# The down projection as Strassen products of 19-block quarters, with 256 moving columns

## The edit

The first 76 blocks of the down projection are computed by Strassen's seven products. They are taken in two groups of 38 blocks; cut into quarters, an operand of the activations is 19 blocks by 512 tokens, and one of the weights 19 blocks by 256 columns, for each of eight column groups of 512. So there are 16 pairs (two groups of blocks by eight column groups), each of seven products, each of four token tiles by 19 matmuls with 256 moving columns. The five sums of activations are made by VectorE at the start of each group and stay in SBUF. Of a pair's five sums of weights VectorE makes three and GpSimd two. VectorE adds the products from PSUM into four float32 quarters in SBUF; they go to the scratch tensor `fscr`, and in the second group they are loaded back from it, added to, and stored again. The final pass now has ten blocks instead of eight, and all of its 4096 columns of partial sums come from `fscr` (before: 3584). The scratch tensor `ascr` is laid out so that a quarter of it is contiguous in each partition. The diff, cut to its core:

```diff
 TOT = 212800
 NREG = 4
 NQ = NFB - NREG
-JL = NFB - 8
-CHUNK0 = [(32, 6), (38, 6), (44, 6), (50, 6), (56, 6), (62, 6), (68, 4), (0, 6), (6, 6), (12, 6), (18, 6), (24, 6), (30, 2),
-          (72, 6)]
-CHUNK1 = CHUNK0[7:13] + CHUNK0[:7] + CHUNK0[13:]
-NCH = 14
+DM = 19
+NG = 2
+NP2 = 8 * NG
...
-    w_fo = din("w_fo", [8, 128, NFB * 512])
+    w_fo = din("w_fo", [NG, 8, 2, 2, 128, DM * 256])
+    w_ft = din("w_ft", [8, 128, TL * 512])
...
+    AOP = [A(i * DM * 1024, DM * 512, BF16) for i in range(7)]
+    ASLOT = [{"M5": 0, "M3": 5, "M2": 1, "M4": 6, "M1": 2, "M6": 3, "M7": 4},
+             {"M5": 1, "M3": 0, "M2": 3, "M4": 2, "M1": 4, "M6": 6, "M7": 5}]
+    RAW = {"11": "M3", "22": "M4", "21": "M6", "12": "M7"}
+    BQ = {"21": A(133 * 1024, DM * 256, BF16), "22": A(144 * 1024, DM * 256, BF16),
+          "12": A(144 * 1024 + DM * 512, DM * 256, BF16), "11": A(144 * 1024 + 2 * DM * 512, DM * 256, BF16)}
+    BT = A(MB + 19456, DM * 256, BF16)
+    CQ = [A(MB + 4096 * i, 1024) for i in range(4)]
...
+    DORD = ("M5", "M3", "M2", "M4", "M1", "M6", "M7")
+    ADDS = {"M5": (("12", 1), ("11", -1)), "M3": (("12", 1), ("22", 1)), "M2": (("21", 1), ("22", -1)),
+            "M4": (("21", 1), ("11", 1)), "M1": (("11", 1), ("22", 1)), "M6": (("22", 1),), "M7": (("11", 1),)}
+    AFTER = {("M3", "12"): "M5", ("M2", "22"): "M3", ("M4", "21"): "M2", ("M4", "11"): "M5", ("M1", "11"): "M4",
+             ("M1", "22"): "M2", ("M6", "22"): "M1", ("M7", "11"): "M1"}
+    ENDS = {"12": "M3", "21": "M4", "22": "M6", "11": "M7"}
+    CPOS = [{"11": 0, "12": 1, "21": 2, "22": 3}]
+    for _ in range(1, NP2):
+        CPOS.append({"11": CPOS[-1]["12"], "12": CPOS[-1]["21"], "21": CPOS[-1]["11"], "22": 3})
+
+    def down_bank(P, n):
+        return 2 * ((7 * P + DORD.index(n)) % 4)
+
+    def f_quad(P, q):
+        r, s = int(q[0]) - 1, int(q[1]) - 1
+        c0 = P % 8 * 512 + s * 256
+        return fscr[r * 512:(r + 1) * 512, c0:c0 + 256].rearrange("(t p) n -> p t n", p=128)
+
+    def c_quad(P, q):
+        return CQ[CPOS[P][q]]
+
+    def down_b(n):
+        return {"M5": BQ["22"], "M2": BQ["11"], "M3": BT, "M4": BT, "M1": BQ["22"], "M6": BQ["12"], "M7": BQ["21"]}[n]
+
+    def down_pe(e, P, n):
+        g = P // 8
+        i = 7 * P + DORD.index(n)
+        if n == "M5":
+            e.wait_ge(bq_in["22"].sem, bq_in["22"][P])
+        elif n == "M2":
+            e.wait_ge(bq_in["11"].sem, bq_in["11"][P])
+        elif n in ("M6", "M7"):
+            e.wait_ge(s2_p.sem, s2_p["b", n, P])
+        else:
+            e.wait_ge(s2_d.sem, s2_d["b", n, P])
+        if P % 8 == 0:
+            if n == "M3":
+                e.wait_ge(aq_in["11"].sem, 32 + 16 * g)
+            elif n == "M4":
+                e.wait_ge(aq_in["22"].sem, 32 + 16 * g)
+            else:
+                e.wait_ge(s2_d.sem, s2_d["a", n, g])
+        if i < 4:
+            e.wait_ge(q_d.sem, q_d["act21", NQ - 1])
+        else:
+            e.wait_ge(f2_d.sem, f2_d["ev", (i - 4) // 7, DORD[(i - 4) % 7]])
+        a, b, bank = aop(g, n), down_b(n), down_bank(P, n)
         ins = None
+        for t in range(4):
+            for k in range(DM):
+                ins = e.matmul(PS[bank + t // 2][:, t % 2 * 256:(t % 2 + 1) * 256],
+                               lhsT=a[:, k * 512 + t * 128:k * 512 + (t + 1) * 128],
+                               rhs=b[:, k * 256:(k + 1) * 256], start=(k == 0), stop=(k == DM - 1))
+            if t == 1:
+                ins.then_inc(f2_pe.sem, f2_pe.mark((n, P, 0)))
+        ins.then_inc(f2_pe.sem, f2_pe.mark((n, P, 1), (n, P)))
...
     def ffn2_pe(e):
+        for P in range(NP2):
+            for n in DORD:
+                down_pe(e, P, n)
...
+    def act_load(e, g, q):
+        h, k0 = int(q[0]) - 1, g * 2 * DM + (int(q[1]) - 1) * DM
+        for b in range(4):
+            e.wait_ge(as_out[b].sem, as_out[b][max(j for j in range(2 * DM * (g + 1)) if act_slot(j) == b)])
+        e.dma_start(out=aop(g, RAW[q]).rearrange("p (k n) -> p k n", n=512), in_=ascr[h, :, k0:k0 + DM, :]).then_inc(
+            aq_in[q].sem, aq_in[q].step)
+
...
     def ffn2_act(e):
+        for q, n in (("12", "M2"), ("11", "M6"), ("22", "M7"), ("21", "M4")):
+            e.wait_ge(q_pe.sem, q_pe[n, NQ - 1])
+            act_load(e, 0, q)
+        for q, n in (("11", "M5"), ("12", "M3"), ("21", "M4"), ("22", "M1")):
+            e.wait_ge(f2_pe.sem, f2_pe[n, 7])
+            act_load(e, 1, q)
...
+    def down_evict(e, P, n):
+        for q, sign in ADDS[n]:
+            c = c_quad(P, q)
+            begins = (n, q) not in AFTER
+            if begins and P >= 8:
+                e.wait_ge(c_in[CPOS[P][q]].sem, c_in[CPOS[P][q]][P])
+            elif begins and P > 0:
+                e.wait_ge(c_out[CPOS[P][q]].sem, 16 * P)
+            elif not begins:
+                e.wait_ge(f2_d.sem, f2_d["ev", P, AFTER[n, q]])
+            for b in range(2):
+                e.wait_ge(f2_pe.sem, f2_pe[n, P, b])
+                ps, cc = PS[down_bank(P, n) + b][:, :], c[:, b * 512:(b + 1) * 512]
+                if begins and P < 8:
+                    ins = e.tensor_scalar(out=cc, in0=ps, scalar1=float(sign), scalar2=None, op0=ALU.mult)
+                elif sign > 0:
+                    ins = e.tensor_tensor(out=cc, in0=ps, in1=cc, op=ALU.add)
+                else:
+                    ins = e.tensor_tensor(out=cc, in0=cc, in1=ps, op=ALU.subtract)
+                ins.then_inc(f2_d.sem, f2_d.mark(("ev", P, n)))
+
+    def down_bsum(e, P, n):
+        out, x, y, op = {"M3": (BT, "12", "22", ALU.subtract), "M4": (BT, "21", "11", ALU.subtract),
+                         "M1": (BQ["22"], "11", "22", ALU.add)}[n]
+        if n == "M3":
+            if P > 0:
+                e.wait_ge(f2_pe.sem, f2_pe["M4", P - 1])
+            e.wait_ge(bq_in["22"].sem, bq_in["22"][P])
+            e.wait_ge(bq_in["12"].sem, bq_in["12"][P])
+        elif n == "M4":
+            e.wait_ge(bq_in["11"].sem, bq_in["11"][P])
+            e.wait_ge(bq_in["21"].sem, bq_in["21"][P])
+            e.wait_ge(f2_pe.sem, f2_pe["M3", P])
+        elif n == "M1":
+            e.wait_ge(f2_pe.sem, f2_pe["M5", P])
+            e.wait_ge(s2_p.sem, s2_p["b", "M7", P])
+        e.tensor_tensor(out=out, in0=BQ[x], in1=BQ[y], op=op).then_inc(s2_d.sem, s2_d.mark(("b", n, P)))
+
+    def down_bsum_pool(e, P, n):
+        out, x, y = {"M6": (BQ["12"], "11", "12"), "M7": (BQ["21"], "21", "22")}[n]
+        e.wait_ge(s2_d.sem, s2_d["b", "M3" if n == "M6" else "M4", P])
+        if n == "M6":
+            e.wait_ge(bq_in["11"].sem, bq_in["11"][P])
+        else:
+            e.wait_ge(bq_in["21"].sem, bq_in["21"][P])
+        e.tensor_tensor(out=out, in0=BQ[x], in1=BQ[y], op=ALU.add).then_inc(s2_p.sem, s2_p.mark(("b", n, P)))
+
+    def down_asum(e, g, n):
+        out = aop(g, n)
+        x, y, op = {"M5": ("11", "12", ALU.add), "M2": ("21", "22", ALU.add), "M1": ("11", "22", ALU.add),
+                    "M6": ("21", "11", ALU.subtract), "M7": ("12", "22", ALU.subtract)}[n]
+        if g == 0 and n in ("M5", "M2"):
+            e.wait_ge(q_pe.sem, q_pe["M3" if n == "M5" else "M4", NQ - 1])
+        elif g == 1 and n in ("M5", "M2", "M1"):
+            e.wait_ge(f2_pe.sem, f2_pe[{"M5": "M2", "M2": "M6", "M1": "M7"}[n], 7])
+        e.wait_ge(aq_in[x].sem, 32 + 16 * g)
+        e.wait_ge(aq_in[y].sem, 32 + 16 * g)
+        e.tensor_tensor(out=out, in0=aop(g, RAW[x]), in1=aop(g, RAW[y]), op=op).then_inc(s2_d.sem, s2_d.mark(("a", n, g)))
+
     def ffn2_dve(e):
+        down_asum(e, 0, "M5")
+        for P in range(NP2):
+            g, starts = P // 8, P % 8 == 0
+            down_bsum(e, P, "M3")
+            if starts:
+                down_asum(e, g, "M2")
+            if P == 0:
+                for b in range(4):
+                    e.wait_ge(as_out[b].sem, as_out[b][max(j for j in range(NFB) if act_slot(j) == b)])
+            down_evict(e, P, "M5")
+            down_bsum(e, P, "M4")
+            down_evict(e, P, "M3")
+            if starts:
+                down_asum(e, g, "M1")
+            down_evict(e, P, "M2")
+            down_bsum(e, P, "M1")
+            if starts:
+                down_asum(e, g, "M6")
+            down_evict(e, P, "M4")
+            if starts:
+                down_asum(e, g, "M7")
+            if P == 7:
+                down_asum(e, 1, "M5")
+            down_evict(e, P, "M1")
+            down_evict(e, P, "M6")
+            down_evict(e, P, "M7")
...
+    def b_load(e, P, q):
+        e.dma_start(out=BQ[q], in_=w_fo[P // 8, P % 8, int(q[0]) - 1, int(q[1]) - 1]).then_inc(
+            bq_in[q].sem, bq_in[q].mark(P))
+
...
     def ffn2_pool(e):
+        lq = NQ - 1
+        for at, qs in ((lq - 1, ("22",)), (lq, ("12", "11"))):
+            e.wait_ge(q_pe.sem, q_pe["M2", at])
+            e.wait_ge(ws_d.sem, ws_d["M3", at])
+            e.wait_ge(ws_p.sem, ws_p["M4", at])
+            for q in qs:
+                b_load(e, 0, q)
+        e.wait_ge(q_pe.sem, q_pe["M7", lq])
```

(150 more changed lines are left out.)

62 lines of the change are left out of this document (40 added, 22 removed).

## What the kernel has to compute

```python
gu = jnp.einsum('bsd,df->bsf', h, w_ffn_in[l])
g, up = jnp.split(gu, 2, axis=-1)
f = jnp.einsum('bsf,fd->bsd', jax.nn.silu(g) * up, w_ffn_out[l])   # the down projection
x = x + rmsnorm(f, post_ffn_g[l])
```

## Where the time went without the edit

| | us |
|---|---|
| median of three executions | 5195.33 |
| the profiled execution's own time | 5199.58 |
| its span (slowest core, core 0) | 5198.0 |
| spans of the eight cores | 5175.6 to 5198.0 |
| TensorE busy (matmuls) | 4978.7 (96%) |
| VectorE, ScalarE, GpSimd busy | 1731.0, 1257.4, 974.3 |
| gate and up projections end on TensorE at about | 3966 |
| final pass (last eight blocks) begins at about | 5054 |

### One profiled run, no edit

The page is one execution under the profiler, slowest core; times in us unless marked ns, Lnnn a source line. Parts: engine busy times, 40 slices in busy tenths (PEclk is TensorE's granted clock), DMA queues, the critical chain, the costliest instruction groups (busy, mean ns, idle before and its releaser), DMA issues.

```text
span 5198.0 us, 62531 instructions; the slowest of 8 cores (5175.6 to 5198.0 us)
## 1 busy us (share of the span) xinstructions
PE 4978.7 (96%) x23680; PEld 2281.3 (44%) x23680; DVE 1731.0 (33%) x2458; ACT 1257.4 (24%) x1953; POOL 974.3 (19%) x624
## 2 busy tenths in 40 slices
PE   4999999999899679999999999999999999999997
PEld 2444444444344334444444444444444444444443
DVE  4322266666211544344344344443442000000006
ACT  5553377777211430101100101100110000000003
POOL 0000000000000003433334334333341000000006
PEclk8999999999999889999999999999999999999999
DMA  7676422223654775454454444544547744454589
GB/s 206 153 167 148 92 56 57 57 55 84 165 115 102 208 201 108 92 105 96 94 108 94 97 103 94 102 98 96 104 94 175 165 94 93 92 96 89 107 191 297
DMA packets 163947, 617.22 MB, mean 119 GB/s; under 512 B 46402, under 2 KB 46786, under 8 KB 120770
## 3 DMA queue, kind: packets, MB, share of 16 engines
q0 software_dynamic: 56448, 372.27, 39.2%
q1 hardware_dynamic: 103172, 226.26, 13.1%
q10 hardware_dynamic: 4032, 14.68, 0.9%
HBM read 887.10 MB, written 98.30 MB: 190 GB/s over the span
## 4 chain that ended last, share of the span: by engine, by line
PE 88%; DMA 6%; DVE 2%; ACT 2%; issue 2%; POOL 0%; SPq 0%; ACTq 0%; DVEq 0%; POOLq 0%
PE ps L1841 20%; PE ps L418 17%; PE ps L1638 16%; PE ps L1630 11%; PE ps L1646 11%; PE ps L1144 8%; PE ps L467 4%; DMA hscr<-SB 1%; DMA SB<-x_own 1%; DMA SB<-w_fo 1%; DMA out<-SB 1%; PE ps L412 1%; DMA SB<-ascr 1%; DMA SB<-w_v 1%; DVE SB L1918 0%
## 5 line engine op out<-in xcount | busy, mean ns | idle before, releaser
L1841 PE MATMUL ps<-SB 128*128 128x512 bf16 x5504 | 1193.5, 380 | 13.7 <-DMA SB<-w_fo 6.6
L418 PE MATMUL ps<-SB 128*128 128x512 bf16 x4608 | 1023.6, 382 | 6.9 <-DMA SB<-w_fm 3.0
L1638 PE MATMUL ps<-SB 128*128 128x512 bf16 x3936 | 876.3, 379 | 0.0
L1725 POOL TENSOR_TENSOR SB<-SB 128x2048 bf16<-128x2048 bf16 x164 | 674.8, 4131 | 976.9 <-PE ps L1638 976.8
L1841 PEld LDWEIGHTS ps<-SB 128*128 128x128 bf16 x5504 | 539.1, 98 | 667.9 <-issue 22.5
L418 PEld LDWEIGHTS ps<-SB 128*128 128x128 bf16 x4608 | 450.1, 99 | 545.6 <-issue 25.0
L1646 PE MATMUL ps<-SB 128*128 128x512 bf16 x2624 | 593.1, 379 | 0.0
L1638 PEld LDWEIGHTS ps<-SB 128*128 128x128 bf16 x3936 | 385.1, 98 | 464.4
L1630 PE MATMUL ps<-SB 128*128 128x512 bf16 x2624 | 579.7, 379 | 0.0
L1144 PE MATMUL ps<-SB 128*128 128x512 bf16 x2048 | 450.1, 383 | 0.0
L1906 DVE TENSOR_TENSOR SB<-ps,SB 128x512 f32<-128x512 f32 x64 | 39.7, 678 | 1095.1 <-PE ps L1841 1095.1
(11 more groups left out here) (139 smaller groups left out, 3144.3 us busy)
## 6 DMA issues: line engine op xcount, KB each, us to landing
SB<-w_fi POOLq DMA_DIRECT2D x172, 1024.0 KB, 9.5
SB<-w_fo POOLq DMA_DIRECT2D x96, 768.0 KB, 7.7
SB<-w_fm POOLq DMA_DIRECT2D x48, 1024.0 KB, 13.2
SB<-w_o POOLq DMA_DIRECT2D x32, 1024.0 KB, 8.7
out<-SB SPq DMA_DIRECT2D x56, 512.0 KB, 11.2
ascr<-SB SPq DMA_DIRECT2D x86, 256.0 KB, 2.0
SB<-ascr SPq DMA_DIRECT2D x12, 1536.0 KB, 30.4
SB<-x_own SPq DMA_DIRECT2D x16, 1024.0 KB, 10.7
```

The source lines that it names most:

```text
L418: ins = e.matmul(ps4(bank), lhsT=u32(key)[:, kc, :], rhs=ht[:, 4 * half:4 * half + 4, kc, :], start=(kc == 0), stop=(kc == KC - 1))
L1638: ins = e.matmul(PS[bank][:, :], lhsT=w[:, k, :], rhs=hsum(n)[:, k, :], start=(k == 0), stop=(k == 15))
L1725: e.tensor_tensor(out=wsum(n), in0=x, in1=y, op=op).then_inc(ws_p.sem, ws_p.mark((n, q)))
L1841: ins = e.matmul(PS[bank][:, :], lhsT=act_blk(k0 + k)[:, tg * 128:(tg + 1) * 128], rhs=u[:, k, :], start=(first and k == 0), stop=(last an ...
```

## A guess before measuring

TensorE was taken to bound the down projection. From 3966 us on, 933 us of products, 50 us idle and 174 us of final pass make 1157 us against 1232 us: 75 us less, 5120 us, range 5075 to 5190.

## Measured

About level: a run takes 0.24% less time than it did.

The changed kernel takes 5190.82 us (median of 34 executions) against 5203.28 us for the kernel before (34, run in turn with it): ratio 0.9976, 95% interval 0.9967 to 0.9984, so faster by 0.24%, or 12 us. Forecast were 5120 us and 75 us less. In the last two experiments four of the eight cores had a lower granted clock, in the kernel before as well; there the other four cores (granted clock 0.973 to 0.980) are compared and no ratio of the whole chip is given.

What follows compares the result with a forecast made beforehand.

Steps and rivals of the forecast that it cites:

- The final pass: End of the down projection: two more blocks and 50 MB moved, hardly starting before the last product ends; 174 us.
- The direction: Whole kernel: faster, by 75 us; chance of faster by over 0.2% put at 0.86.
- The gain on TensorE: Down projection's products: 8512 matmuls of 256 columns take 933 us in place of 1054 us, saving 121 us.
- The estimate on the line: Matmul pace in the products: between 56 ns at 128 columns and 216.8 ns, giving 110 ns at 256.
- one rate for all traffic: Final pass: 50 MB priced from the old pass's 273 GB/s at DMA share 0.85, giving 157 to 184 us.
- The first start: Start of the down projection: activations (10 MB), a pair's weights (5 MB) and VectorE's sums leave TensorE idle 30 us.
- The pairs and the second start: All 16 pairs, the second group's activations included: 20 us of TensorE waits.
- GpSimd's chain: Within a pair: GpSimd's two sums, 9.8 us each, chained with VectorE's; about 26 us against 25 us of three products.
- the 13 us counted for the loads of the weights: Within a pair: time available for loading the weights, some 13 us.
- The strongest way to slower: Every pair waits some 8 us, for GpSimd's chain or competing weights; 112 us more, 5232 us; slower by over 0.2%: 0.10.

Runs made afterwards that it cites:

- the last two experiments: Changed kernel with final-pass weights and both groups' activations cut; then also all weight sums on VectorE: 5101.9 and 5087.1 us on four cores, ratios 0.982 and 0.979.

## Afterwards

### Why the prediction was wrong

The direction was right and the size was not: forecast were 75 us less, measured 12 us less (ratio 0.9976, 0.9967 to 0.9984), and 5190.82 us lies a microsecond outside the range of 5075 to 5190 us.

**The gain on TensorE was right.** Seven products in place of eight, at half the moving columns, were to take 110 ns a matmul, 933 us in place of 1054. They took 109.2 ns each where they ran freely. The estimate on the line between 56 ns at 128 columns and 216.8 at 512 held. (The Trainium skill, TensorE: Matmul & The Clock Gate, section Back-to-back issue gap, gives N / 2.4 + 2.5 ns as the gap of a single, isolated matmul at full clock, by estimate 109.2 ns at 256 columns; the stream of 2356 in this trace keeps that pace. For a stream with weight loads the same section gives about 131 ns at 512 columns, where the kernel before took 216.8 ns; there the measurement decides.)

**The main cause of the small gain: DMA traffic in three heaps, at which TensorE stops, the largest at the head of the final pass.** The final pass was forecast at 174 us, from 50 MB of sums, residual and output at 273 GB/s or more. It took 209.5. This is the largest term that was mis-sized, 35 of the 68 us missed. What was left out: the ten blocks' weights, 10.5 MB, which were issued only from 30 us before the end of the last product on. Most of their buffers hold operands of the products until late in the last pair; the first ones were free earlier (the first about 21 us), but their loads stand behind GpSimd's last sum of weights in its program. Beside them one store of 0.5 MB took 48.1 us to land, the loads of the sums behind it went out 49 us after the last product, and the first addition came after 59 us. TensorE waited 31 us there, 24 for the weights and 7.6 for a bank that the additions had to free, and ran between the waits at about half its pace. With these weights cut to a tenth, and nothing else changed, the first addition came after 18 us, the final pass took 168.7 us, and the kernel 40 us less (5154.5 us, ratio 0.9898). With the last stores left out instead, so that no load waited for a store to land, it took only 8 us less, by ratios whose intervals overlap, and TensorE waited 39 us for the weights in place of 24. So the amount was the cause, and the store that held up the loads only the place where it showed.

**Weights are dearer than their bytes.** At 4982 to 5031 us the DMA engines were 95% taken at 187 GB/s; the queue of the weights alone held them for 79% of the time to bring 6.8 MB, which is some 175 GB/s. At 5031 to 5166 us they were as full at 314 GB/s. The trace of the kernel before had shown the rate. In the middle of its down projection, at 4300 to 4700 us, its queue of weights stands as (packets, MB, share of the 16 engines' time):

```profile
q0 software_dynamic: 5904, 29.94, 43.7%
```

That is 29.94 MB in 43.7% of 400 us, some 171 GB/s. A forecast by one rate for all traffic could not see that. Whether it is the queue, or that all eight cores load the same weights, was not tried. The small transfers suffer with it. (The Trainium skill, DMA: Bandwidth & Descriptors, section Queues, rings and completion order, says that a DMA engine takes turns between its queues packet by packet; a short store beside a full queue of long packets would then crawl, and the 48.1 us of the store agree with it. That the turns are the reason was not tried.)

**The first start was forecast at 30 us and took 44.** The reason given, 10 MB of activations and 5 MB of weights that come in only as the projections end, was right in kind: with the activations cut to one block of 19, 23 us went. The 44 us are three waits of 26.0, 7.6 and 5.6 us, and 4.7 us by which the first four products ran slower than 109.2 ns a matmul. Two parts were left out: TensorE's clock (granted 0.56 in the window of the first wait and 0.83 in the 51 us behind it, in which these products run), which is the 4.7 us, and the clash of VectorE with GpSimd, which is told next and is the third wait.

**The pairs and the second start were forecast at 20 us and took 42.** The 42 us are 26 us of waits at the second start, 7 us of waits in the other pairs and 9 us of matmuls slower than 109.2 ns, most of them behind a wait. GpSimd's chain (two of a pair's sums of weights, made between VectorE's) was put at 26 us against the 25 of three products. Between the starts that was close: the first group ran almost without a wait, the second with 0.2 to 3.1 us a pair, 7 us in all. All but 0.6 us of these stand before the second product, whose sum waited for a quarter of the weights: there the 13 us counted for the loads of the weights were too short, and not the chain. It has a part in this all the same: with all sums on VectorE the first load for the next pair goes out 12 us ahead of the second and not 9, and these waits are gone. The estimate was too kind at the two starts, where VectorE's sums of activations are in the same chain: a sum of 5.2 us that begins during GpSimd's waits for its end and takes 12.35 us. The fifth product (M1) then waited 5.6 us at the first start and 11.2 at the second. With VectorE making all five sums, and the traffic cut, these fell to 2.0 and 2.5 us, and four cores' median was 14.8 us lower than with the same cuts alone. (The Trainium skill, SBUF — State Buffer, section SBUF: two separate sides, says that the port that VectorE and GpSimd share is held for a whole instruction and the other "fully blocks"; both traces of such an overlap, 12.35 and 14.17 us, agree.) The second start also waited 12 us for a quarter of weights behind two loads of activations; with these cut the wait was gone.

**The account nearly closes.** With the final pass's weights and both groups' activations cut, four cores took 5101.9 us (median) against 5194.6 before, 93 us less; with GpSimd's sums on VectorE as well 107 us less, of the 121 us that TensorE saves. By this measure the changed kernel alone, in other executions, was about 24 us less (5170.4); by the slowest of eight cores, which counts, it was 12, as its cores lie further apart. So the three heaps gave back about 68 us and GpSimd's sums 15. These are upper bounds of what a better order could win, since the cut kernels leave out loads that the kernel before also made, and hid. The strongest way to slower, some 8 us of waits in every pair, did not come: all pairs away from the starts together waited 7 us.

**Still open:** whether the final pass's weights could be loaded earlier or in smaller parts without a new wait, and whether part of the 15 us that GpSimd's sums cost can be had while all traffic stays. What is known is one point: with all sums on VectorE and the traffic as it is, the kernel was 9 us faster by ratios whose intervals overlap. The first weights of the final pass then went out as the last pair's first product ended, a load of sums in that pair was held up beside them for 31 us, and TensorE behind it for 34.6 us.

### What to carry to other kernels

When a change saves time on the engine that sets the pace and fills SBUF to do so, ask first what can no longer be loaded ahead, and count all bytes that fall due between the last product of one stage and the first result of the next: weights, operands, sums, gains, not only those of the new scheme. Look also at what stands before these loads in the program of the engine that issues them. Price the bytes by the rate at which each queue moves them when the DMA engines are full, not by one mean rate, and expect a small store or load that shares that stretch to take as long as the heap. A wait in the profile names the transfer that came last; take that one away alone and see whether the wait only moves before you call it the cause.
